# One stream of attention steps with the projections, the convolution and part of the output projection between them, in the Fox layers of a four-layer trunk

**Profiler page.** The page is one execution under the profiler, slowest core; times in us unless marked ns, Lnnn a source line. Parts: engine busy times, 40 slices in busy tenths (PEclk is TensorE's granted clock), DMA queues, the critical chain, the costliest instruction groups (busy, mean ns, idle before and its releaser), DMA issues.

```text
span 3759.8 us, 47468 instructions; the slowest of 8 cores (3752.6 to 3759.8 us)
## 1 busy us (share of the span) xinstructions
PE 3385.2 (90%) x17776; PEld 1615.3 (43%) x17776; DVE 1411.6 (38%) x1837; ACT 1296.6 (34%) x2031; POOL 119.6 (3%) x229
## 2 busy tenths in 40 slices
PE   4868899999988879999996888999998888899998
PEld 1334334444455534444432443444444554344443
DVE  2642241111546774111265221411125677711115
ACT  3037741101357752100220677210014777411013
POOL 0000000000000000000000000000000000000000
PEclk8989999999999989999998998999999999999999
DMA  4200203212022111312101001131220221131212
GB/s 120 35 10 13 35 1 56 43 31 45 9 37 32 32 23 29 62 30 49 32 10 26 16 13 29 18 61 31 44 37 15 33 36 19 28 57 32 47 28 90
DMA packets 41567, 131.01 MB, mean 35 GB/s; under 512 B 4368, under 2 KB 4496, under 8 KB 41328
## 3 DMA queue, kind: packets, MB, share of 16 engines
q0 software_dynamic: 32400, 110.54, 17.3%
q1 hardware_dynamic: 8944, 17.44, 1.5%
HBM read 229.90 MB, written 8.59 MB: 63 GB/s over the span
## 4 chain that ended last, share of the span: by engine, by line
PE 82%; DVE 7%; ACT 6%; issue 4%; DMA 1%; ACTq 0%; DVEq 0%; SPq 0%; POOL 0%; POOLq 0%
PE ps L301 34%; PE ps L417 11%; PE ps L503 10%; PE ps L791 9%; PE ps L616 3%; PE ps L311 3%; PE ps L724 3%; PE ps L691 2%; ACT U L719 2%; PE ps L339 2%; PE ps L840 2%; PE ps L642 1%; DVE hT_sb L357 1%; DVE U L627 1%; DMA xT_sb<-xT 1%
## 5 line engine op out<-in xcount | busy, mean ns | idle before, releaser
L301 PE MATMUL ps<-hT_sb,ring 128*128 128x512 bf16 x5952 | 1289.8, 380 | 24.9 <-ACT U L571 17.9
L301 PEld LDWEIGHTS ps<-hT_sb,ring 128*128 128x128 bf16 x5952 | 582.6, 98 | 731.4 <-issue 32.9
L480 ACT ACTIVATE U<-ps 128x2048 bf16<-128x2048 f32 x88 | 165.2, 1877 | 1371.4 <-PE ps L301 1371.3
L483 DVE TENSOR_TENSOR U<-U,ps 128x2048 bf16<-128x2048 bf16 x84 | 192.2, 2288 | 950.1 <-PE ps L301 922.7
L791 PE MATMUL ps<-hT_sb,ring 128*128 128x512 bf16 x1536 | 375.8, 398 | 77.4 <-ACT U L852 45.4
L417 PE MATMUL ps<-U 128*128 128x512 bf16 x1792 | 433.2, 385 | 9.9 <-DVE U L706 5.1
L719 ACT ACTIVATE U<-ps 128x512 bf16<-128x512 f32 (+3 forms) x640 | 308.4, 534 | 254.4 <-PE ps L695 186.9
L503 PE MATMUL ps<-U,ring 128*128 128x512 bf16 x1792 | 387.4, 379 | 0.0
L329 ACT ACTIVATE U<-xT_sb 128x512 bf16<-128x512 f32 x288 | 178.2, 628 | 358.3 <-DVE xT_sb L422 310.5
L724 PE MATMUL ps<-U 128*128 128x512 bf16 (+3 forms) x640 | 229.9, 363 | 50.0 <-ACT U L719 37.8
L417 PEld LDWEIGHTS ps<-U 128*128 128x128 bf16 x1792 | 176.5, 99 | 224.9 <-issue 21.3
(11 more groups left out here) (115 smaller groups left out, 2554.2 us busy)
## 6 DMA issues: line engine op xcount, KB each, us to landing
ring<-ffn_in POOLq DMA_DIRECT2D x88, 512.0 KB, 5.2
ring<-ffn_out POOLq DMA_DIRECT2D x16, 896.0 KB, 8.1
xT_sb<-xT SPq DMA_DIRECT2D x8, 1024.0 KB, 22.7
U<-ffn_out POOLq DMA_DIRECT2D x16, 512.0 KB, 13.2
yT<-xT_sb SPq DMA_DIRECT2D x16, 512.0 KB, 3.3
ring<-c_v POOLq DMA_DIRECT2D x14, 512.0 KB, 5.1
ring<-ab_att POOLq DMA_DIRECT2D x8, 768.0 KB, 7.3
ring<-ab_cx POOLq DMA_DIRECT2D x8, 512.0 KB, 6.2
```

The source lines that it names most:

```text
L301: inst = nc.tensor.matmul(ps[0:m, banks[tt], :], lhsT=w.ap[:, kc, c0:c0 + m], rhs=hT[:, kc, tt * 512:(tt + 1) * 512], start=(kc == 0), sto ...
```

**Starting point.**

| | us |
|---|---|
| median of 3 runs | 3774.98 (3760.79 to 3800.92) |
| profiled execution, its own time | 3760.79 |
| its span, slowest core | 3759.8 |
| PE busy, VectorE (DVE) busy, ScalarE (ACT) busy | 3385.2, 1411.6, 1296.6 |
| first Fox layer: gate, convolution, first pair | 40 to 225 |
| first Fox layer: attention steps | 225 to 497 |
| first Fox layer: output projection | 497 to 558 |
| second Fox layer: gate, convolution, first pair | 1918 to 2066 |
| second Fox layer: attention steps | 2066 to 2326 |
| second Fox layer: output projection | 2326 to 2386 |

**Task.**

```python
def rms_norm(x, g):
    y = x * lax.rsqrt(jnp.mean(x * x, axis=-1, keepdims=True) + EPS)
    return y * g

# fox_conv_layer(h): the stage that is changed (layers 0 and 2)
proj = h @ w_in                      # q, k, v (512 columns each), f_logit (8), u_b, u_c, u_x (512 each)
c = jnp.cumsum(jax.nn.log_sigmoid(f_logit + f_bias), axis=1)
s = einsum('bqhd,bkhd->bhqk', q, k) * 64 ** -0.5 + c[t] - c[s]     # causal, 8 heads of 64
a_out = softmax(s) @ v
z = u_c * u_x                        # 512 channels
b_out = u_b * (conv_w[0] * z[t - 2] + conv_w[1] * z[t - 1] + conv_w[2] * z[t])
mix = concatenate([a_out, b_out]) @ w_out

# the trunk: x is (8, 2048, 1024), 4 layers, SwiGLU with 2816 hidden units
for layer in range(4):
    h = rms_norm(x, norm_mix[layer])
    x = x + (fox_conv_layer(h) if layer % 2 == 0 else hgrn2_layer(h))
    x = x + swiglu(rms_norm(x, norm_ffn[layer]))
return rms_norm(x, final_norm)
```

**Modification.** The Fox layer is written anew. All work is cut into items of one PSUM bank (512 columns): an item is eight matmuls, and its evacuation is issued one item later (`pump`, banks 5 to 7 in turn). The stage ahead of attention keeps the gate (now in four pieces), q and k of the first pair, and v of the first two pairs. The 320 steps of all heads form one list; in each quarter of 80 steps the items of `plan` are spread evenly: q and k of the next pair, v of the last two pairs, and the four convolution groups, tile by tile. In the last quarter 16 partial output projections (seven of the eight input chunks) follow. v is projected 256 columns at a time, and the fixed rows and ones are set by GpSimd.

```diff
-            nm = Norm(gcol, [6, 7], 20)
+            nm = Norm(gcol, [2, 3], 13)
...
                 self.nk, self.rhs = nk, rhs
+                self.jmap = jmap or list(range(nk))
...
-                    rr = [self.rhs(j, t) for j in range(j0, j1)]
+                    rr = [self.rhs(self.jmap[j], t) for j in range(j0, j1)]

                     def fn():
                         inst = None
                         for j in range(j0, j1):
-                            inst = nc.tensor.matmul(ps[:, b, :], lhsT=w.ap[:, j, cs], rhs=rr[j - j0].ap,
+                            inst = nc.tensor.matmul(ps[:, b, :], lhsT=w.ap[:, self.jmap[j], cs], rhs=rr[j - j0].ap,
...
         def fox_layer(gl, ai, rd, gnext):
...
+            KB = 1024
+            qa = lambda h: abuf((h % 4) * 4 * KB, 4 * KB)
+            ka = lambda h: abuf((16 + (h % 4) * 4) * KB, 4 * KB)
+            vp = lambda p: abuf((32, 38, 32, 44)[p] * KB, 6 * KB, shape=("p (a b) -> p a b", dict(a=16)))
+            PT = [abuf((50 + i) * KB, KB) for i in range(4)]
+            rb = abuf(54 * KB, 2 * KB, F32)
+            TY = [abuf(o * KB, 2 * KB, F32) for o in (56, 85)]
+            Z = abuf(58 * KB, 514 * 4, F32)
+            bout = lambda j, t: abuf((61 + 4 * j if j < 3 else 4) * KB + t * KB, KB)
+            aout = lambda j, t: abuf((73 + 4 * j if j < 3 else 0) * KB + t * KB, KB)
+            F0, F1 = abuf(8 * KB, 8 * KB, F32, parts=8), abuf(24 * KB, 8 * KB, F32, parts=8)
+            ones1 = abuf(44 * KB, KB, BF16, parts=8)
+            chl = abuf(73 * KB, 12 * KB, BF16, parts=8, shape=("p (a b) -> p a b", dict(a=3)))
+
+            pend = []
+            nbank = [0]
+
+            def pump(fl):
+                if not fl:
+                    return
+                mm, evac = fl.pop(0)
+                b = 5 + nbank[0] % 3
+                nbank[0] += 1
+                mm(b)
+                pend.append((evac, b))
+                if len(pend) > 1:
+                    e, eb = pend.pop(0)
+                    e(eb)
+
+            def flush():
+                while pend:
...
+            def item(wd, c0, m, t, evac):
+                use, done = wd
+
+                def mm(b):
+                    proj_tile(use(), c0, m, b, t)
+                    done()
+                return (mm, lambda b: evac(b, t))
+
+            def f_evac(b, t):
+                sl = slice(t * 512, (t + 1) * 512)
+                T.op(ACT, lambda: nc.scalar.activation(out=F0.ap[:, sl], in_=ps[0:8, b, :], func=AF.Exp, scale=-1.0, bias=nfb),
+                     reads=flat_res(bank[b], deriv_res), writes=F0.res)
+                T.op(ACT, lambda: nc.scalar.activation(out=F0.ap[:, sl], in_=F0.ap[:, sl], func=AF.Ln, scale=1.0,
+                                                       bias=one_ap[0:8, :]),
+                     reads=flat_res(F0, deriv_res), writes=F0.res)
+
+            def f_chain(t):
+                sl = slice(t * 512, (t + 1) * 512)
+                init = 0.0 if t == 0 else F1.ap[:, t * 512 - 1:t * 512]
+                T.op(DVE, lambda: nc.vector.tensor_tensor_scan(out=F1.ap[:, sl], data0=ones1.ap, data1=F0.ap[:, sl], initial=init,
+                                                               op0=ALU.mult, op1=ALU.subtract),
+                     reads=flat_res(ones1, F0, F1), writes=F1.res)
+                prev, rest = F1, F0
+                for k in range(3):
+                    T.op(DVE, lambda: nc.vector.tensor_copy(out=chl.ap[:, k, sl], in_=prev.ap[:, sl]), reads=prev.res,
+                         writes=chl.res)
+                    if k < 2:
+                        T.op(DVE, lambda: nc.vector.tensor_tensor(out=F0.ap[:, sl], in0=prev.ap[:, sl], in1=chl.ap[:, k, sl],
+                                                                  op=ALU.subtract),
+                             reads=flat_res(prev, chl), writes=F0.res)
+                        prev = F0
...
+            def fixed_ones(p):
+                T.op(POOL, lambda: nc.gpsimd.memset(vp(p).ap[:, :, 64:128], 1.0), writes=vp(p).res + [pool_ser])
...
+            def qk_items(g):
+                wd = lazy(("ab_qk", gl, g), ab_qk_d[ai, g], 256, 8)
+
+                def evac(b, t, which):
+                    for hh in range(2):
+                        dst = (ka if which else qa)(2 * g + hh)
+                        o, i_ = dst.ap[0:64, t * 512:(t + 1) * 512], ps[hh * 64:hh * 64 + 64, b, :]
+                        if which == 0:
+                            T.op(DVE, lambda: nc.vector.tensor_scalar(out=o, in0=i_, scalar1=0.125, scalar2=None, op0=ALU.mult),
+                                 reads=[bank[b]], writes=dst.res)
+                        else:
+                            T.op(DVE, lambda: nc.vector.tensor_copy(out=o, in_=i_), reads=[bank[b]], writes=dst.res)
+                fl = []
+                for t in range(4):
+                    for which in range(2):
+                        fl.append(item(wd, which * 128, 128, t, lambda b, t, which=which: evac(b, t, which)))
+                return fl
+
+            def v_items(pp):
+                use, done = lazy(("ab_v", gl, pp), ab_v_d[ai, pp], 256, 8)
+                fl = []
+                for t2 in range(8):
+                    def mm(b, t2=t2):
+                        w = use()
+
+                        def fn():
+                            inst = None
+                            for k in range(2):
+                                tt = 2 * t2 + k
+                                for kc in range(NKC):
+                                    inst = nc.tensor.matmul(ps[:, b, k * 256:(k + 1) * 256],
+                                                            lhsT=hT[:, kc, tt * 128:(tt + 1) * 128], rhs=w.ap[:, kc, :],
+                                                            start=(kc == 0), stop=(kc == NKC - 1))
+                            return inst
+                        T.op(PE, fn, reads=flat_res(w, ht_res[t2 // 2]), writes=[bank[b]])
+                        done()
+
+                    def evac(b, t2=t2):
+                        for a in range(2):
+                            v = vp(2 * pp + a)
+                            i4 = ps[:, b, :].rearrange("p (k a e) -> p k a e", k=2, a=4)
+                            for hh in range(2):
+                                T.op(DVE, lambda: nc.vector.tensor_copy(out=v.ap[:, 2 * t2:2 * t2 + 2, hh * 128:hh * 128 + 64],
+                                                                        in_=i4[:, :, 2 * a + hh, :]),
+                                     reads=[bank[b]], writes=v.res)
+                    fl.append((mm, evac))
+                return fl
+
+            def conv_items(j):
+                wcx = lazy(("ab_cx", gl, j), ab_cx_d[ai, j], 256, 8)
+                wcb = lazy(("ab_cb", gl, j), ab_cb_d[ai, j], 128, 4)
+                cw = lambda tap: small[:, C_CONVW + (gj * 3 + tap) * 4 + j:C_CONVW + (gj * 3 + tap) * 4 + j + 1]
+
+                def ec(b, t):
+                    ty = TY[t % 2]
+                    T.op(ACT, lambda: nc.scalar.copy(out=ty.ap, in_=ps[:, b, :]), reads=[bank[b]], writes=ty.res)
+
+                def ex(b, t):
+                    ty = TY[t % 2]
+                    if t == 0:
+                        T.op(DVE, lambda: nc.vector.memset(Z.ap[:, 0:2], 0.0), writes=Z.res)
+                    else:
+                        T.op(DVE, lambda: nc.vector.tensor_copy(out=Z.ap[:, 0:2], in_=Z.ap[:, 512:514]), reads=Z.res,
+                             writes=Z.res)
+                    T.op(DVE, lambda: nc.vector.tensor_tensor(out=Z.ap[:, 2:514], in0=ty.ap, in1=ps[:, b, :], op=ALU.mult),
+                         reads=flat_res(ty, bank[b], Z), writes=Z.res)
+
+                def eb(b, t):
+                    ty = TY[t % 2]
+                    T.op(DVE, lambda: nc.vector.tensor_scalar(out=ty.ap, in0=Z.ap[:, 0:512], scalar1=cw(0), scalar2=None,
+                                                              op0=ALU.mult),
+                         reads=flat_res(Z, small_res), writes=ty.res)
+                    for tap in (1, 2):
+                        T.op(DVE, lambda: nc.vector.scalar_tensor_tensor(out=ty.ap, in0=Z.ap[:, tap:tap + 512], scalar=cw(tap),
+                                                                         in1=ty.ap, op0=ALU.mult, op1=ALU.add),
+                             reads=flat_res(Z, ty, small_res), writes=ty.res)
+                    bo = bout(j, t)
+                    T.op(DVE, lambda: nc.vector.tensor_tensor(out=bo.ap, in0=ty.ap, in1=ps[:, b, :], op=ALU.mult),
+                         reads=flat_res(ty, bank[b]), writes=bo.res)
+                fl = []
+                for t in range(4):
+                    fl += [item(wcx, 0, 128, t, ec), item(wcx, 128, 128, t, ex), item(wcb, 0, 128, t, eb)]
+                return fl
...
+            wf = lazy(("ab_f", gl), ab_f_d[ai], 8, 4)
...
+            ff = [item(wf, 0, 8, t, f_evac) for t in range(4)]
+            fq = qk_items(0)
+            for h in (0, 1):
```

(163 more changed lines are left out.)

147 lines of the change are left out of this document (3 added, 144 removed).

**Forecast.** The stream was taken as PE bound with few gaps. Savings of 63 us in the second Fox layer and 83 in the first sum to 146, plus some 10 for three banks: 3775 - 155 = 3620 us, 3560 to 3690 in 8 cases of 10.

**Outcome.** Change in run time: -3.6%.

| | before | after |
|---|---|---|
| median, us | 3768.11 | 3633.3 |
| ratio, 95% interval | | 0.9641, 0.959 to 0.9693 |
| profiled execution, its own time, us | 3760.79 | 3641.27 |
| span of the slowest core, us | 3759.8 | 3640.2 |
| first Fox layer: from 0 to the first score matmul, stream, rest to the first FFN matmul | 237.3, 255.2, 67.2 | 107.8, 327.0, 50.8 |

The kernel is 3.6% faster. One of the four executions after the change took 4103.76 us, with a lower granted clock on one die; the median of the four counts it, the ratio does not, and the other three took 3625.2, 3625.32 and 3641.27 us. The borders of the stages are read from PE's instructions in the trace of the slowest core (core 4 in both): a stage ends where the first score matmul, the last value matmul and the FFN's first matmul stand.

The account below looks back on a forecast made before the run.

Parts of the forecast that it names:

- The stage ahead: Second Fox layer, before the stream: 20 items of eight matmuls, 35 us, plus the gate's 10 us; 45 instead of 148 us.
- The stream: Second Fox layer's attention steps: 217 us of PE work plus 107 moved in, less some 7; 317 instead of 260 us.
- The rest of the output projection: Second Fox layer, after the stream: 144 of 256 matmuls stay, at VectorE's pace; some 43 instead of 60 us.
- The first layer: First Fox layer: first norm holds the start back; stages put at 75, 317 and 43 us, 83 us less.
- The term that was wrong: Evacuation in three banks, added on top of both layers' stage savings: some 10 us more saved.
- The other side: Stream: PE waits 0.3 us more per exponential in 640 steps, 192 us come back, about 3810 us; slower 0.04.

**Why the prediction was right.**

The forecast was 3620 us with 3560 to 3690; measured were 3633.3 us, 135 less than before instead of 155. The mechanism was right: PE (TensorE) is the limit of the Fox layers, it stood still in parts of them, and moved work fills these parts. That the number came so close is in part luck, since several terms were off in opposite directions.

**The main cause.** PE does the same projections and stands still less. In the second Fox layer, from the end of the FFN ahead of it to the first matmul of the FFN behind it, PE was idle for 87.1 of 483.0 us before the change and is for 42.2 of 416.2 us after it: 45 of the 66.8 us gained. The other 22 us are busy time, 395.9 us before and 374.0 after. Three things bear on them, none of them tried alone. v is projected 256 columns at a time instead of 128, and its matmuls are busy for 31.2 instead of 37.0 us in the second layer:

```profile
L642 PE MATMUL ps<-ring,hT_sb 128*128 128x128 bf16 x512 | 37.0, 219 | 4.2 <-DVE U L653 3.9
L645 PE MATMUL ps<-ring,hT_sb 128*128 128x256 bf16 x256 | 31.2, 281 | 1.8 <-DVE U L623 1.8
```

The granted clock fell less often: it was 0.69 in the 50 us ahead of the old attention and 0.87 in its last pair, and it is 0.93 or more in every stretch of the new layer; busy time times the missing part of the clock, an estimate, is some 10 us less. And the trace after the change lacks some 30 matmul records of the stream (1556, where a variant that issues the same matmuls has 1587), some 6 us at 0.216 us for each, which count as idle here.

Two runs show where the gain comes from. First, the place of the convolution: with three of its four groups put back ahead of the attention steps, the kernel took 3678.88 us, and each Fox layer 27 to 29 us more. The stage ahead grew by 62.5 us there, and the stream of attention steps gave back only 35.2. Of these 27.3 us 8 are PE's idle time (50.2 instead of 42.2 us in the layer). 19 are busy time, of which some 11, by estimate, are the clock: two quarters of that stream ran at a mean granted clock of 0.90, and at 1.00 with the convolution among the steps. Second, the stage ahead of the attention lost its waits: PE's named waits there fell from 44.4 to 11.8 us in the second layer. About 20 us of that were one wait behind memsets in VectorE's queue; setting them by GpSimd in the old kernel, and nothing else, cut this wait from 25.6 to 5.9 us, each Fox layer by 17 to 19 us and the whole to a ratio of 0.9903. With the three groups ahead the layer is still 39.5 us shorter than before the change (443.5 to 483.0), so both parts are needed for the 66.8 us.

**What it rests on.** Most of the gain needs banks in turn and evacuations issued one item later. With a single bank and evacuation at once the kernel took 3747.74 us, 0.6% under the old one; with three banks and evacuation at once 3665.38 us; with two banks and the later evacuation 3642.38 us. The Trainium skill ("Perfetto Trace Analysis", Matmuls) says that independent matmul groups should rotate through PSUM banks so that the evacuation of one overlaps the next; the trace agrees: with one bank PE waited 1.5 to 1.6 us ahead of each v item behind the first, and with three banks seven of the eight followed one another without a gap. That evacuation at once is worse shows in ScalarE's queue: its copy in the convolution waited 24.4 us for its own matmuls, with the exponentials behind it, and PE waited 29.0 us for exponentials in the stream; issued an item later, the copy waited 2.2 us and PE 15.6. The Trainium skill ("PSUM — Partial Sum Buffer", Engine vs sequencer instructions) calls that queue a strict FIFO, and these rows agree.

**The second layer, term by term.** The stage ahead was put at 45 instead of 148 us and is 49.9 instead of 164.0 (the old stage began some us earlier than the forecast had it, where the FFN ends). The stream was put at 317 instead of 260 and is 316.2 instead of 251.9. That this agrees to a microsecond is luck: 317 us was a sum of PE's busy time, the old stream's and the moved matmuls', and PE is busy for only 295.5 us; 20.7 us without a matmul record, which the sum left out, fill the difference. The old stream's share was too large in it: it took 217 us from a stretch that began 8 us too early, and the old stream itself has 211.8. The rest of the output projection was put at 43 instead of 60 and is 50.1 instead of 67.1. The sum was 63 us less, and it is 66.8.

**The first layer.** It was put at 83 us less and is 74.2. From 40 us on, as the forecast counted, its stages were put at 75, 317 and 43 us; they took 67.8, 327.0 and 50.8. The stage ahead was shorter and the other two were longer than forecast. The stream had been costed like that of the second layer. In its first 110 us the granted clock was 0.84 on average, in the second layer's first quarter 1.00:

```profile
108.00:218.00 110.00, 103.83 (x495) 50.57 (x504) 40.22 (x76) 63.01 (x125) 10.26 (x9) 0.84 0.11 18
218.00:435.00 217.00, 204.55 (x1064) 98.19 (x1082) 88.80 (x151) 134.28 (x274) 5.28 (x10) 1.00 0.14 23
```

These are stretches of the changed kernel's first stream: 495 matmuls in 110 us, then 1064 in 217. The variant with one bank points to the clock as the cause: its first stream had a mean clock of 0.99, and there both streams took the same time, 351.6 and 352.3 us:

```profile
132.70:484.30 351.60, 306.47 (x1587) 143.88 (x1586) 128.96 (x226) 196.76 (x398) 15.53 (x19) 0.99 0.12 20
1979.30:2331.60 352.30, 305.36 (x1587) 142.81 (x1586) 128.95 (x226) 196.92 (x398) 16.22 (x20) 0.99 0.13 22
```

**The term that was wrong.** The forecast added 10 us for the evacuation in three banks on top of the stages. They did not come. It had read 37.9 us of PE's waits in the old layer as waits for the one pair of filler banks; 28.4 of them lie ahead of the attention, 25.6 in the one wait behind the memsets, and the shorter stage ahead already held these. The stream had been costed with few gaps, so the gaps that the banks close there were counted twice. The banks are worth far more than 10 us, as the runs above show, but the sum already held them.

**A part that gains nothing.** The 112 matmuls of the output projection in the last quarter were forecast to leave the rest 17 us shorter, and they do; but they make the stream longer by as much. Without them the last quarter fell from 80.7 to 62.3 us, the rest grew from 50.1 to 65.1 and the layer took 3.3 us less, at 3617.23 us in all. With them the rest is not PE's: it is busy for 40.41 of 50 us there, behind single matmuls with an addition and a norm's square each.

**The other side.** The strongest way to a slower kernel was that each value matmul stands behind items of 1.7 us and PE then waits 0.3 us more for an exponential in each step. PE waited for exponentials 15.6 us in the 320 steps of the second layer, 0.05 us a step, and 19.6 us in the old layer.

**The rest of the distance.** In the profiled execution the two layers gained 141 us and the whole 119.5. Most of what is left over lies behind the second Fox layer, which the change does not touch: 1386.1 us from its end to the end of the program, 1367.1 before. There the slowest core ran 100 us at a mean granted clock of 0.76, where the kernel before had 0.91 in the stretch of the same work; other executions of the changed kernel took 3625.2 and 3625.32 us.

**What to carry to other kernels.**

Add up TensorE's work in the stretch that is to take more of it, and look at who limits it now: work put into a stretch where PE waits for another engine costs there only a part (62.5 us of work cost 35.2), in part because the granted clock stayed higher. Where PE is busy nearly throughout, as in the last quarter, further matmuls cost most of their price: 24 us of them (112 at 0.216 us) cost 18.6. Give such items two or three PSUM banks in turn and issue an evacuation one item after its matmuls, so that no in-order queue stands behind work that is not done: without either, 114 of the 135 us were gone here. Look for one long wait at a stage's border first; a few memsets in the queue of the engine that everything waits for cost 1% of this kernel.

**What the runs showed of the hardware.**

The granted clock of TensorE had a third value. In the first layer of the changed kernel it stood at 0.81, between the two levels of 1.2 and 2.4 GHz (0.5 and 1.0), on every core as the stream began (100 to 130 us). With the convolution ahead, 80 us of matmuls with PE busy for 39.7 us in each 40 ran at 0.81, and that layer's stage ahead grew by 75 us for work that took 62.5 in the second layer:

```profile
100.00:140.00 40.00, 39.73 (x180) 19.69 (x181) 21.04 (x48) 2.92 (x5) 1.58 (x3) 0.81 0.19 33
140.00:180.00 40.00, 39.73 (x151) 16.57 (x153) 21.55 (x39) 4.10 (x7) 0.53 (x1) 0.81 0.08 14
```

It came back late in the profiled execution of the changed kernel, behind the second Fox layer, on two cores of one die: core 4, the slowest, ran at 0.81 from 3117 to 3216 us and core 6 of the same die at 1.00, with 366 and 447 matmuls in the same time (core 5 was as core 4, core 7 as core 6):

```profile
3117.00:3216.00 99.00, 97.09 (x366) 40.11 (x371) 35.02 (x45) 22.61 (x27) 2.64 (x5) 0.81 0.16 27
3117.00:3216.00 99.00, 96.52 (x447) 43.40 (x446) 36.80 (x45) 24.29 (x28) 5.27 (x10) 1.00 0.26 43
```

The Trainium skill ("TensorE: Matmul & The Clock Gate", Seeing it yourself) names such a state, 13/16 of full speed for a whole die while several cores run dense matmuls, held while the load lasts. The value agrees (0.81). That it takes the whole die does not in the late stretch. That it lasts as long as the load does not either: in the changed kernel's first layer it ended between 180 and 200 us, and the same dense stream went on at 1.00 with PE busy for 204.55 of 217 us. What starts and ends it was not tried.

GpSimd sets a tile's fixed rows about as fast as VectorE (1.80 us for 6 x 2048 bf16 after, 1.77 us on VectorE before), so the gain of moving them is only that they leave VectorE's queue.
